# A gated feed-forward stage: block products for the up projection, and down moved behind all of it

**Trace summary.** One profiled execution on the slowest core, in us unless ns is written; L12 is line 12 of the kernel. 1 busy time (PEld: TensorE's weight loads), 2 busy tenths in 40 slices (PEclk: granted clock), 3 DMA queues, 4 the chain that ended last, 5 costly groups with the idle time before them and its releaser, 6 DMA issues.

```text
span 2524.6 us, 37840 instructions; the slowest of 8 cores (2497.3 to 2524.6 us)
## 1 busy us (share of the span) xinstructions
PE 2450.8 (97%) x14012; PEld 1284.1 (51%) x14012; DVE 1051.8 (42%) x2054; ACT 685.1 (27%) x1330; POOL 151.1 (6%) x285
## 2 busy tenths in 40 slices
PE   5999999999999999999999999999999999999997
PEld 3455454544555555555544555455545554554553
DVE  5425353535454232222233644534533453445357
ACT  5444444532212212000023522022202220220233
POOL 0000000000000000000000000000000000000000
PEclk9999999999999999999999999999999999999998
DMA  9414544445776565633253333332244224433334
GB/s 233 95 34 93 134 102 134 91 111 125 179 191 168 150 167 139 155 59 66 51 147 67 55 63 72 67 67 51 47 76 84 51 48 78 81 70 67 67 70 160
DMA packets 85461, 250.38 MB, mean 99 GB/s; under 512 B 8180, under 2 KB 10340, under 8 KB 82694
## 3 DMA queue, kind: packets, MB, share of 16 engines
q0 software_dynamic: 40464, 144.79, 32.5%
q1 hardware_dynamic: 44808, 103.08, 12.4%
HBM read 345.72 MB, written 46.52 MB: 155 GB/s over the span
## 4 chain that ended last, share of the span: by engine, by line
PE 93%; ACT 2%; DMA 2%; DVE 2%; issue 2%; SPq 0%; DVEq 0%; ACTq 0%
PE ps L915 87%; DMA a_S<-sgla 1%; PE ps L1102 1%; PE ps L1095 1%; DMA a_xb<-xo 1%; PE ps L1071 1%; PE ps L928 1%; PE ps L1082 1%; ACT L1224 1%; ACT a_Ao L1224 0%; PE ps L941 0%; PE ps L1079 0%; PE ps L1183 0%; DVE a_nT L1493 0%; DVE a_zx L1493 0%
## 5 line engine op out<-in xcount | busy, mean ns | idle before, releaser
L915 PE MATMUL ps<-a_nT,ring 128*128 128x406 bf16 (+3 forms) x4224 | 757.7, 337 | 1.9 <-ACT a_ogT L1224 1.4
L915 PE MATMUL ps<-a_n2T,ring 128*128 128x406 bf16 (+1 forms) x4224 | 727.6, 334 | 0.0
L915 PEld LDWEIGHTS ps<-a_nT,ring 128*128 128x128 bf16 x4224 | 407.0, 98 | 332.0 <-issue 25.2
L915 PEld LDWEIGHTS ps<-a_n2T,ring 128*128 128x128 bf16 x4224 | 408.5, 97 | 318.1 <-issue 1.6
L915 PE MATMUL ps<-ring,a_actb 128*128 128x512 bf16 (+1 forms) x1728 | 358.4, 380 | 0.0
L2107 POOL DMA_DIRECT2D ring<-wflat x280 | 150.2, 545 | 2287.8 <-PE ps L915 2236.7
L915 PEld LDWEIGHTS ps<-ring,a_actb 128*128 128x128 bf16 (+1 forms) x1728 | 159.2, 99 | 198.2 <-issue 13.4
L1493 DVE TENSOR_TENSOR a_z<-a_z,ps 128x512 f32<-128x512 f32 x216 | 147.4, 687 | 247.9 <-PE ps L915 246.2
L1496 DVE TENSOR_SCALAR a_gc<-a_gte,sb_cst 128x404 f32<-128x404 f32 (+3 forms) x176 | 66.8, 380 | 368.4 <-ACT a_gte L1224 368.2
L1224 ACT ACTIVATE a_asb<-ps 128x406 bf16<-128x406 f32 (+1 forms) x132 | 66.9, 507 | 516.8 <-PE ps L915 516.8
L1499 DVE SCALAR_TENSOR_TENSOR a_gc<-a_gte,sb_cst,a_gc 128x404 f32<-128x404 f32 (+3 forms) x352 | 188.5, 535 | 37.7 <-DVE a_gc L1496 0.9
(11 more groups left out here) (128 smaller groups left out, 1405.6 us busy)
## 6 DMA issues: line engine op xcount, KB each, us to landing
ring<-wflat POOLq DMA_DIRECT2D x272, 512.0 KB, 7.4
a_S<-sgla SPq DMA_DIRECT2D x64, 512.0 KB, 5.8
o_glas<-a_S SPq DMA_DIRECT2D x64, 512.0 KB, 3.6
a_xb<-xo SPq DMA_DIRECT2D x9, 1024.0 KB, 11.5
a_z<-xo SPq DMA_DIRECT2D x9, 1024.0 KB, 16.5
y<-a_z SPq DMA_DIRECT2D x18, 512.0 KB, 3.1
o_glap<-a_U SPq DMA_DIRECT2D x4, 512.0 KB, 2.8
ring<-wflat POOLq DMA_DIRECT2D x8, 256.0 KB, 8.7
```

The costliest lines, as they stand in the source:

```text
L915: ins = pe.matmul(ps[p0:p0 + M, b, 0:N], lhsT=lhs(kc), rhs=rhs(kc), start=kc < split, stop=kc >= kcn - split)
```

**Timings so far.**

| | value |
|---|---|
| time, median of 3 runs (lowest to highest) | 2528.07 us (2519.61 to 2578.58) |
| span of the profiled execution (slowest core, core 4) | 2524.6 us |
| spans of the even cores | 2517.3 to 2524.6 us |
| spans of the odd cores | 2497.3 to 2504.4 us |
| mean granted TensorE clock, core 4 | 0.993 |
| busy share PE / VectorE / ScalarE / GpSimd | 97% / 42% / 27% / 6% |
| share of the chain that ended last: PE / ScalarE / DMA / VectorE / issue | 93% / 2% / 2% / 2% / 2% |
| bytes moved by DMA | 250.38 MB, mean 99 GB/s |

**Task.**

```python
# h = x + merged @ w_o                       h: (tokens, 2048)
n2 = rmsnorm(h, norm_ffn_g)
a, gt = jnp.split(n2 @ w_ffn_up, 2, axis=-1)             # up: 2048 -> 2 x 5632
gc, ffn_new = causal_dwconv(gt, ffn_prev, ffn_conv_w)    # 3 taps along tokens, per channel
ff = (jax.nn.silu(gc + ffn_conv_b) * a) @ w_ffn_down     # down: 5632 -> 2048
y = rmsnorm(h + ff, final_norm_g)
```

**Change tried.** Two chunks of one kind (a or gate) and the 16 k-blocks are seen as a 2x2 by 2x2 block product, with the k-blocks in halves of 8 and the tokens in halves of 610 (546 on odd cores), and computed by Strassen's scheme (Winograd's form) with 7 block products for 8. The sums of tokens (S1 to S4) are made once on VectorE; the sums of weights are made for each pair of chunks on GpSimd, in three tiles T and in place in the ring. Products accumulate in PSUM, with snapshots (`snap`) on ScalarE in between and the last additions on VectorE. The first tap of the convolution goes from VectorE to ScalarE. Chunks 0 and 1 keep the plain product (FS). All of up now runs ahead of down. Of the 44 finished chunks the 14 of part 1 stay in SBUF; the other 30 are written to DRAM and loaded again. The residual h goes to DRAM too and comes back in pieces of 512 columns, and down is ordered by column group, with three parts (16, 14, 14 chunks) in each.

```diff
-FPARTS = [8, 10, 10, 8, 8]
-NAS = 12
+DPARTS = [(0, 16), (16, 14), (30, 14)]
+KEPT = 1
+PRODS = ["P1", "P7", "P6", "P4", "P5", "P2", "P3"]
...
+        self.SUB = -(-self.TH // 4)
+        self.H2 = 2 * self.SUB
+        mid = self.LG // 4 * 2
+        self.PIECE = [(0, mid), (mid, self.LG), (self.LG, self.TY)]
...
+def down_order():
+    return [(g, p) for g in range(4) for p in ((0, 1, 2) if g == 3 else (1, 0, 2))]
...
+    def quad(self, kind, c2, under):
+        b = self.next_blk()
+        x = (0, 6)[self.quads % 2]
+        self.quads += 1
+        bank = {"P1": x, "P6": x, "P5": x, "P3": x, "P7": 2, "P4": 2, "P2": 4}
+        for i, pr in enumerate(PRODS):
+            for sub in range(2):
+                self.add("ST", kind, c2, pr, sub, banks=(self.bank(bank[pr] + sub),), blk=b)
+            for it in under.get(i, ()):
+                self.add(*it)
...
+        for c2 in range(1, FC // 2):
+            c = 2 * c2
+            self.quad("g", c2, {0: [("prod", c - 2)], 1: [("prod", c - 1), ("gcol", c - 2), ("gcol", c - 1)],
+                                2: [("gs0", c), ("gs0", c + 1)], 5: [("tap", c)], 6: [("tap", c + 1), ("conv1", c)]})
+            self.quad("a", c2, {0: [("conv2", c)], 1: [("silu", c), ("conv1", c + 1)], 2: [("conv2", c + 1)], 4: [("silu", c + 1)]})
...
+        for x, (g, p) in enumerate(order):
+            for ti in self.last:
+                self.add("D", g, p, ti, banks=(self.nbank(8),), blk=b)
...
 TensorE
+    def mixed(bk, lhs, rhs, opens):
+        b = bk[0]
+        for k in range(8):
+            ins = pe.matmul(ps[:, b, 0:R.SUB], lhsT=lhs(k), rhs=rhs(k), start=opens and k == 0, stop=k == 7,
+                            skip_group_check=True)
+        ins.then_inc(S.full[b], 1)
...
+            clear(bk[0])
+            if pr == "P1":
+                mixed(bk[0], lambda k: blk[:, k, 0:128], lambda k: L.n2T[:, k, i0:i0 + R.SUB], True)
+            elif pr == "P2":
+                mixed(bk[0], lambda k: blk[:, 8 + k, 0:128], lambda k: L.n2T[:, 8 + k, i0:i0 + R.SUB], True)
+            elif pr == "P7":
+                q.wait_ge(S.tw, made + 2)
+                q.wait_ge(S.sa, 2)
+                mixed(bk[0], lambda k: blk[:, k, 128:256], lambda k: L.S[2][:, k, i0:i0 + R.SUB], True)
+            elif pr == "P6":
+                q.wait_ge(S.tw, made + 3)
+                q.wait_ge(S.sa, 3)
+                mixed(bk[0], lambda k: t[1][:, k, :], lambda k: L.S[1][:, k, i0:i0 + R.SUB], False)
+            elif pr == "P4":
+                q.wait_ge(S.tw, made + 4)
+                mixed(bk[0], lambda k: t[2][:, k, :], lambda k: L.n2T[:, k + 8, i1:i1 + R.SUB], False)
...
 ScalarE
+            if pr in ("P1", "P6", "P7"):
...
+                go(L.snap[i][sub][:, :], ps[:, b, 0:R.SUB], AF.Copy).then_inc(S.free[b], 1)
...
 VectorE
+            tt(s1, x(0, 1), x(1, 1), ALU.add).then_inc(S.sa, 1)
+            tt(s3, x(0, 0), x(0, 1), ALU.subtract).then_inc(S.sa, 1)
...
+            if pr in ("P4", "P5", "P2"):
...
+                    ins = tt(L.asb[j][:, i0:i0 + R.SUB], ps[:, b, 0:R.SUB], snap[:, :], ALU.add)
...
+                if x < 2:
+                    ins = stt(dst, g[:, x0 + k:x1 + k], cst[:, w + k:w + k + 1], dst, ALU.mult, ALU.add)
...
+                tt(L.act_to[c][:, x0:x1], L.gcv[c % 2][:, x0:x1], L.asb[c % 2][:, x0 + 2:x1 + 2], ALU.mult).then_inc(S.actb, 1)
...
 SyncE
+                sp.dma_start(out=C.act_ds[R.name][c], in_=L.act_to[c][:, :]).then_inc(S.spill[c % 2], 16)
...
+        elif kind == "up_end":
+            q.wait_ge(S.h_out[0], 64)
+            q.wait_ge(S.h_out[1], 16 * (R.NO - 4))
+            q.wait_ge(*K.filled("ST", "a", FC // 2 - 1, "P3", 1))
+            for ti in P.last[:4]:
+                load_piece(0, ti, L.zg[0][ti], C.h_d, S.z[ti])
...
+            for c in range(*DPARTS[0]):
+                sp.dma_start(out=L.act[c][:, :], in_=C.act_ds[R.name][c]).then_inc(S.act_in[0], 16)
...
 GpSimd
+    def mix(i):
+        sl, kind, c2 = P.slots[i][0], "ga"[(i - first) % 2], 1 + (i - first) // 2
+        blk = C.ring[:, sl * SLOT:(sl + 1) * SLOT].rearrange("p (k n) -> p k n", k=16)
+        made = 4 * (i - first)
+        t1, t2, t4 = [v[:, :, :] for v in L.T[kind == "a"]]
+        b11, b12, b21, b22 = blk[:, 0:8, 0:128], blk[:, 0:8, 128:256], blk[:, 8:16, 0:128], blk[:, 8:16, 128:256]
...
+        q.wait_ge(S.w[sl], K.ring_at[i])
+        if c2 > 1:
+            q.wait_ge(*K.filled("ST", kind, c2 - 1, "P5", 1))
+        pool.tensor_tensor(out=t1, in0=b12, in1=b11, op=ALU.subtract).then_inc(S.tw, 1)
+        q.wait_ge(S.tw, made + 1)
+        pool.tensor_tensor(out=b12, in0=b22, in1=b12, op=ALU.subtract).then_inc(S.tw, 1)
+        pool.tensor_tensor(out=t2, in0=b22, in1=t1, op=ALU.subtract).then_inc(S.tw, 1)
+        q.wait_ge(S.tw, made + 3)
+        pool.tensor_tensor(out=t4, in0=b21, in1=t2, op=ALU.subtract).then_inc(S.tw, 1)
...
         for x in P.slots[i]:
             if x in held:
+                if first <= held[x] + 1 <= last:
+                    mix(held[x] + 1)
                 b, k = P.blk_end[held[x]]
                 q.wait_ge(S.full[b], k)
```

More of the change, by code:

```diff
@@ L89, in __init__, with part_of @@
         self.QUADS = [tuple(whole[:4]), tuple(whole[4:])] + [(t,) for t in range(1 + self.NFULL, self.NCH)] + [(0,)]
[L92 to L109, removed]
+def part_of(c):
+    return next(p for p, (c0, n) in enumerate(DPARTS) if c0 <= c < c0 + n)
+def down_order():
+    return [(g, p) for g in range(4) for p in ((0, 1, 2) if g == 3 else (1, 0, 2))]
 def weight_plan(prefix):
@@ L142, in weight_plan @@
         pl.append(("w_o", 0, 16, 512 * g, 512))
[L143 to L151, removed]
+    for c2 in range(FC // 2):
+        pl.append(("w_ffn_up", 0, 16, DFF + 256 * c2, 256))
+        pl.append(("w_ffn_up", 0, 16, 256 * c2, 256))
+    for g, p in down_order():
+        c0, n = DPARTS[p]
+        pl.append(("w_ffn_down", c0, n, 512 * g, 512))
     return pl
@@ L578, in ffn @@
         R = self.R
-        parts = fparts()
-        self.part_of = {c: p for p, (c0, n) in enumerate(parts) for c in range(c0, c0 + n)}
+        self.quads = 0
         self.add("spg", 0)
         self.add("spg", 1)
[L583 to L619, removed]
-            b = self.next_blk()
[L621 to L638, removed]
@@ new lines, in ffn @@
+        b = self.next_blk()
+        for qr in range(4):
+            for j in range(2):
+                self.add("FS", "g", j, qr, banks=(self.nbank(6 if qr < 2 else 8),), blk=b)
+            if qr < 2:
+                self.add("n6b", self.n6 - 2 + qr, banks=(self.bank(6), self.bank(7)))
+        self.add("S")
+        self.add("gs0", 0)
+        self.add("gs0", 1)
+        self.add("tap", 0)
+        self.add("tap", 1)
+        b = self.next_blk()
+        under = {0: [("conv1", 0)], 1: [("conv2", 0), ("silu", 0)], 2: [("conv1", 1)], 3: [("conv2", 1), ("silu", 1)]}
@@ new lines, in ffn @@
+        for qr in range(4):
+            for j in range(2):
+                self.add("FS", "a", j, qr, banks=(self.nbank(8),), blk=b)
+            for it in under[qr]:
+                self.add(*it)
+        for c2 in range(1, FC // 2):
[3 more added lines that the diff above has]
+            self.quad("a", c2, {0: [("conv2", c)], 1: [("silu", c), ("conv1", c + 1)], 2: [("conv2", c + 1)], 4: [("silu", c + 1)]})
@@ new lines, in ffn @@
+        self.add("up_end")
+        for it in [("prod", FC - 2), ("prod", FC - 1), ("gcol", FC - 2), ("gcol", FC - 1), ("late",)]:
+            self.add(*it)
+        self.last = list(range(R.NO - 2)) + [R.NO - 1, R.NO - 2]
+        order = down_order()
+        for x, (g, p) in enumerate(order):
+            b = self.next_blk()
+            first, final = x % 3 == 0, x % 3 == 2
+            if x == 3:
+                self.add("z_in", 2)
+            if x == 4:
+                self.add("z_in", 3)
+            if x == 10:
+                self.add("z_back")
+            before = None
+            for ti in self.last:
+                self.add("D", g, p, ti, banks=(self.nbank(8),), blk=b)
+                if final and before is not None:
+                    self.after_sum(g, before)
+                before = ti
+            if final:
+                self.after_sum(g, before)
@@ L815, in __init__ @@
[L815 to L825, removed]
@@ L826, in __init__ @@
-        self.gcol = [first("gcol%d" % i, [128, NP, NCOL]) for i in range(2)]
-        self.gfin = ar.at("gfin", [128, D], F32, R0)
-        self.junk = ar.at("junk", [128, 512], BF16, R2 + NAS * TY * 2 + 64)
+        H2, SUB = R.H2, R.SUB
+        self.n2T = ar.at("n2T", [128, KC, 2 * H2], BF16, R0)
+        o_e = o5 + ZSZ + 1088
+        self.junk6 = ar.at("junk6", [128, 512], BF16, o5 + ZSZ)
+        t = Bump(ar, o_end, AR)
+        self.xn = [t("xn%d" % i, [128, D], BF16) for i in range(2)]
@@ new lines, in __init__ @@
+        o_s = up64(R1 + KC * TH * 2)
+        t = Bump(ar, o_s, o5)
+        self.S = [t("S%d" % (i + 1), [128, 8, H2], BF16) for i in range(4)]
```

(257 more changed lines are left out.)

222 lines of the change are left out of this document (122 added, 100 removed).

**Effect.** New time over old: 1.011, so slower.

| | before | after |
|---|---|---|
| time, median | 2528.07 us | 2551.75 us (5 runs) |
| ratio after / before, 95% interval | | 1.011 (1.009 to 1.013) |
| span of the profiled execution | 2524.6 us, core 4 | 2547.8 us, core 5 |
| spans of the even cores | 2517.3 to 2524.6 us | 2511.8 to 2515.5 us |
| spans of the odd cores | 2497.3 to 2504.4 us | 2544.2 to 2547.8 us |

A forecast was written before the change was run, and what follows sets the result against it. The prediction took TensorE, in one unbroken run of matmuls, to bound the kernel where the change acts. Sum: 2528 - 85 + 3 + 8 - 3 + 21 = 2472 us, between 2445 and 2540.

The forecast's parts named there:

- strongest rival: Block products: GpSimd's mixes and VectorE's two-input instructions hold each other up, or mixes overrun; 17 us each, 2565 us; slower 0.18.
- 0.5 us of stall: In the 42 block products of 14.3 us: an allowance for TensorE stalling in each, 21 us in all.
- a mix whose price was left open up to 3.3 us: GpSimd's four mixes per block product, unpriced; over 3.3 us each, they and the DMA issues would overrun 14.3 us.
- Even cores still set the end: Whole kernel: odd cores save 76 us but end 20 us earlier, so even cores remain the slowest.
- The columns removed: 84.6 us: Up stage: 42 pairs of blocks each lose 4,816 matmul columns at 2.39 per ns, all on the path.
- Weight loads did stay hidden: Up stage: a 305-column matmul should last 128 ns, above the 97 ns of a weight load, hiding the loads.
- Up to down, 8 us: Where up turns into down: wait for chunks, h and weights that must land inside 30 us; 8 us.
- the start, 3 us: Start of the channel mixer: sums on VectorE and copies of h to DRAM add perhaps 3 us.
- the tail: End of the kernel: the forecast took 3 us off the time here.

**Why the prediction was wrong.**

The forecast was 2472 us (2445 to 2540), faster; measured were 2551.75 us, above the whole range and 1.1% slower. The forecast had named the way in which it failed, GpSimd and VectorE holding each other up, as its strongest rival and priced it at 2565 us. It gave slower by over 2% a chance of 0.18 and a time within 2% one of 0.30, and put 0.5 us of stall into each block product in its sum instead.

**The main cause, shown.** The weight mixes on GpSimd hold up VectorE. With the same mixes made by VectorE, and nothing else changed, the kernel took 2456.77 us, 95 us less than the changed kernel and 0.973 of the kernel before (0.971 to 0.975). With the mixes left out behind the first pair of blocks it took 2467.85 us. A tap over 544 columns took 1439 ns in the mean beside the mixes, 1118 beside mixes of half the size, and 779 without them; a copy of two columns took 1119, 635 and 167 ns. With GpSimd filling tiles instead, so that it wrote SBUF and read nothing, the taps took 779 ns although GpSimd was busier. So VectorE's instructions with two inputs in SBUF and GpSimd's instructions that read SBUF hold each other up. The Trainium skill's page "SBUF — State Buffer" (Who interferes with whom) says just this: a VectorE instruction with two SBUF inputs contends with a GpSimd instruction that reads SBUF, not with one that only writes. The traces agree: 779 ns beside the fills, 1439 beside the mixes.

**How it reached TensorE.** On an even core VectorE was busy 96% of a stretch of four block products (62.34 of 65 us). With the mixes left out the same work took it 32.5 us (of 58.4), so close to half of the 62 us was holding. Its late taps made ScalarE's silu late, behind which ScalarE's queue kept a snapshot, without which TensorE could not reuse the bank; its late sums did the same directly. A pair of block products took 32.4 us for 29.2 us of matmuls. The up stage of core 4 lasted 713.4 us, with the mixes on VectorE 648.5: the holding gave back 65 us.

**The step that failed: 0.5 us of stall in each block product, 21 us.** It measured 1.5 us on even cores, 65 us. The forecast had what it needed to see this: VectorE's two-input work, some 5 us for a block, and a mix whose price was left open up to 3.3 us. The mixes measured 2.3 to 2.4 us in the mean, 9.5 us for a block, below that bound; but the bound was that of GpSimd's queue alone. Since the two kinds of work hold each other up, their sum has to fit into the block: 9.5 us of mixes and 5.5 of taps and products (measured with the mixes left out) make 15.0 us, for 14.6 us of matmuls. With the mixes halved the sum was 11.0 us, and TensorE on that core waited for neither snapshots nor sums. This sum is an estimate: it tells that the block does not fit, and gives too little of the loss, 0.4 us for the 1.5 measured.

**"Even cores still set the end": the second miss.** Odd cores have narrower blocks (273 columns) but the same mixes of 1,024 elements. Their pure matmul time for a block is 7 x 1.875 = 13.1 us, and VectorE, held as long as on even cores (busy 191.5 of 200 us), made it 15.6 us. The up stage of core 5, down's share taken out at 213.4 ns a matmul, went from 645 us to 688; that of core 4 from 720 to 713. With the mixes on VectorE they are 582 and 649 us, and both kinds of core end between 2443 and 2454 us.

The granted clock fell on odd cores, but it cost next to nothing. After a stall of 2.9 us the same 16 matmuls took 2.90 and then 2.51 us for 1.87, and the windows of core 5 around it (length, PE, PEld, VectorE, ScalarE, GpSimd busy, then the granted clock, DMA) read:

```profile
1622.00:1628.00 6.00, 5.67 (x49) 4.47 (x46) 6.00 (x4) 3.58 (x9) 5.86 (x3) 1.00 0.81 131
1628.00:1630.50 2.50, 0.00 (x0) 0.00 (x0) 2.50 (x3) 0.79 (x4) 2.36 (x2) 1.00 0.57 115
1630.50:1633.50 3.00, 2.90 (x16) 2.06 (x17) 3.00 (x4) 0.25 (x1) 1.51 (x1) 0.65 0.00 0
1633.50:1636.00 2.50, 2.50 (x17) 1.88 (x16) 2.50 (x7) 1.62 (x3) 0.00 (x0) 0.74 0.00 0
1636.00:1642.00 6.00, 6.00 (x54) 4.98 (x52) 5.22 (x7) 2.12 (x6) 3.27 (x3) 1.00 0.21 53
```

1.00 is 2.4 GHz; 0.65 and 0.74 are stretches spent partly at the lower level, 1.2 GHz, after TensorE had stood. The starts of four pairs of block products in a row, behind their first wait, on core 5:

```profile
1630.60 3.11 PE L943 MATMUL ps<-b_S,b_T 128*128 128x273 bf16 x16 [2.93 <-ACT b_snap L1261]
...
1662.32 3.57 PE L943 MATMUL ps<-b_S,b_T 128*128 128x273 bf16 x16 [2.65 <-ACT b_snap L1261]
...
1693.91 2.03 PE L943 MATMUL ps<-b_S,b_T 128*128 128x273 bf16 x16 [2.66 <-ACT b_snap L1261]
...
1725.40 2.03 PE L943 MATMUL ps<-b_S,b_T 128*128 128x273 bf16 x16 [2.66 <-ACT b_snap L1261]
```

From start to start, the two pairs that began with a fall of the clock took 31.7 and 31.6 us, the third, without one, 31.5. VectorE, busy 30.2 of 31.5 us, set the pace there, and the time that TensorE lost at the lower level came off its later waits, but for 0.2 us at most. This is read from one trace; no run takes the clock apart from the stalls.

**The columns removed: 84.6 us, mis-sized.** With no stall left, the up stage of core 4 fell by 71 us (720 to 649). A 305-column matmul came every 130.4 ns (16 in 2.09 us), not the 127.6 of the forecast; 4,704 times 2.8 ns are the missing 13 us. Weight loads did stay hidden.

**Up to down, 8 us, and the start, 3 us.** The changed kernel waited 2.7 us (core 4) and 6.3 us (core 5) for chunks from DRAM where up turns into down. With faster up stages core 5 waited 16.0 us (mixes on VectorE) and 17.6 (mixes left out) at that place; why it is more there was not tried. At the start no wait stands out. Down and the tail kept their time: 392 and 393 us on core 4 before and after, 350 and 351 on core 5. The waits for chunks are in the later figures, so the rest took 1.5 and 5.5 us less; the forecast had 3 us for it.

**What to carry to other kernels.**

Before work goes to GpSimd, add up its time with that of VectorE's instructions that read two tensors from SBUF: they hold each other up, so it is their sum that must fit the stretch, not each by itself (15.0 us in 14.6 did not fit, 11.0 did). An idle GpSimd can cost more than a busy VectorE: 168 mixes of 2.3 to 2.4 us there held up VectorE, while the same mixes at 0.69 us on VectorE cost no time at all. Where TensorE is the bound, check each kind of core by itself when a fixed cost meets blocks of different width, for the narrow ones lose first.
